# Seven products of quarters in place of eight in a final 512 x 1024 x 1024 projection, with three of the sums on GpSimd

## What was changed

The final projection is done in quarters: the merged operand and the weight are cut into 2 x 2 blocks (256 tokens x 512 and 512 x 512), and seven products of sums of blocks replace the eight plain ones, in Winograd's form of Strassen's scheme. Each product is two halves of 128 tokens, 12 matmuls each; three products add into a bank that holds an earlier one. VectorE makes the four sums of the merged blocks, one weight difference, all low parts, and adds every product to the quarters of `x_fin` that it belongs to. GpSimd makes the other three weight differences, each 128 x 2048 elements. ScalarE makes the high parts.

```diff
@@ sync
+            nc.sync.wait_ge(S["w_lo_done"], 2 * G_FIN - 1)
+            load_fin("w_landed0", b11, 0, 0)
+            nc.sync.wait_ge(S["pv"], 8)
+            load_fin("b12_landed", b12[:, :, :], 0, 1)
+            nc.sync.wait_ge(S["w_lo_done"], 2 * G_FIN)
+            load_fin("w_landed1", b21, 1, 1)
+            nc.sync.wait_ge(S["d_lo"], 7 * CHUNKS + 1)
+            nc.sync.wait_ge(S["pool_made"], 2)
+            load_fin("w_landed0", b11, 1, 0)
@@ gpsimd
+            gp.wait_ge(S["t_made"], 4 * CHUNKS + 1)
+            gp.wait_ge(S["w_landed0"], 16 * G_FIN)
+            gp.tensor_tensor(b12[:, :, :], b12[:, :, :], b11, ALU.subtract).then_inc(S["pool_made"], 1)
+            gp.wait_ge(S["pool_made"], 2)
+            gp.wait_ge(S["w_landed1"], 16 * G_FIN)
+            gp.wait_ge(S["tile_made"], T_BR + 8)
+            gp.tensor_tensor(f_two[:, :, :], b21, b12[:, :, :], ALU.subtract).then_inc(S["pool_made"], 1)
+            gp.wait_ge(S["pool_made"], 3)
+            gp.wait_ge(S["w_landed0"], 16 * G_FIN + 16)
+            gp.tensor_tensor(f_four[:, :, :], b11, f_two[:, :, :], ALU.subtract).then_inc(S["pool_made"], 1)
@@ vector
             for j in range(2 * KT):
                 n = T_BR + j
-                if j in (10, 12):
-                    split_lo(G_FIN, 1, (j - 10) // 2)
+                if j == KT + 1:
+                    v.wait_ge(S["w_landed1"], 16 * G_FIN)
+                    v.wait_ge(S["b12_landed"], 16 * CHUNKS + 16)
+                    v.tensor_tensor(w_sum[:, 1, 4:8], b21, b12[:, :, :], ALU.subtract).then_inc(S["t_made"], 1)
+                if j == KT + 3:
+                    fin_weight(1, 0, b11, 1)
+                if j == KT + 5:
+                    fin_weight(1, 1, w_sum[:, 1, 4:8], 2)
...
-                if j > KT:
-                    merged_low(j - KT - 1)
+                if j == KT + 3:
+                    v.wait_ge(S["merged"], 4)
+                    v.tensor_tensor(f_sum[:, 1], f11, f21, ALU.subtract).then_inc(S["op_made"], 1)
+                if j == KT + 4:
+                    fin_operand(0, f11, 1)
+                if j == KT + 6:
+                    fin_operand(1, f_sum[:, 1], 2)
+            def fin_add(u, i, j, bank):
+                x = x_last[u][i][j]
...
+                v.tensor_tensor(x, x, bank, ALU.add).then_inc(S["x_drained"], 1)
...
+            v.tensor_tensor(f21, f21, f22, ALU.add).then_inc(S["op_made"], 1)
+            fin_weight(0, 0, b11, 3)
+            fin_operand(2, f12, 3)
+            v.wait_ge(S["op_made"], 4 * CHUNKS + 2)
+            v.tensor_tensor(f_sum[:, 3], f21, f11, ALU.subtract).then_inc(S["op_made"], 1)
...
+            v.tensor_tensor(f11, f12, f_sum[:, 3], ALU.subtract).then_inc(S["op_made"], 1)
...
+            for u in range(2):
+                fin_add(u, 0, 0, FIN_X[u])
+            fin_weight(0, 1, f_two[:, :, :], 4)
+            fin_operand(3, f_sum[:, 3], 4)
+            for u in range(2):
+                fin_add(u, 1, 1, FIN_V[u])
+            fin_weight(1, 0, b12[:, :, :], 5)
+            fin_operand(0, f21, 5)
+            for u in range(2):
+                fin_add(u, 0, 0, FIN_W[u])
+            fin_weight(1, 1, f_four[:, :, :], 6)
+            fin_operand(1, f22, 6)
+            fin_operand(2, f11, 7)
+            fin_weight(0, 0, b21, 7)
...
@@ tensor
-            for g in range(2):
-                for t in range(TB):
-                    n = T_FIN + 4 * g + t
-                    made(project(G_FIN + g, (1 + g) % 2, n, t % 2, t, tokens=True,
-                                 ready=("mg_lo", 0) if g == 0 and t == 0 else None))
+            def fin_product(i, slot, half, operand, banks, start=True, stop=True):
+                t_.wait_ge(S["d_lo"], 7 * CHUNKS + i)
+                t_.wait_ge(S["a_lo"], 7 * CHUNKS + i)
+                for u in range(2):
+                    for k in range(4):
+                        for q, (w, x) in enumerate(((w_hi, f_hi), (w_hi, f_lo), (w_lo, f_hi))):
+                            mm = t_.matmul(banks[u], x[:, operand, k, P * u:P * (u + 1)], w[:, slot, 4 * half + k, :],
+                                           start=(start and k == 0 and q == 0), stop=(k == 3 and q == 2), skip_group_check=not start)
+                    mm.then_inc(S["res_made"], 1)
...
+            fin_product(1, 1, 0, 0, FIN_X)
+            fin_product(2, 1, 1, 1, FIN_V)
+            fin_product(3, 0, 0, 2, FIN_W)
+            t_.wait_ge(S["x_drained"], 8 + 2)
+            fin_product(4, 0, 1, 3, FIN_X, start=False)
+            t_.wait_ge(S["tile_free"], T_BR + 16)
+            fin_product(5, 1, 0, 0, FIN_Z)
+            t_.wait_ge(S["x_drained"], 8 + 4)
+            fin_product(6, 1, 1, 1, FIN_V, start=False)
+            t_.wait_ge(S["x_drained"], 8 + 10)
+            fin_product(7, 0, 0, 2, FIN_Z, start=False)
```

More of the change, by code:

```diff
@@ L234, in program @@
         og_lo = at("og_lo", 0, [P, KT, SEQ], F32R)
+        f_hi = at("f_hi", -32 * K, [P, 4, 4, 2 * P], F32R)
+        f_lo = at("f_lo", -16 * K, [P, 4, 4, 2 * P], F32R)
+        f_sum = at("f_sum", -16 * K, [P, 4, 4, 2 * P])
+        f_two = at("f_two", 0, [P, 4, 512])
+        f_four = at("f_four", 16 * K, [P, 4, 512])
+        (f11, f12), (f21, f22) = [[m_all[:, KT + 4 * j:KT + 4 * j + 4, 2 * P * i:2 * P * (i + 1)] for j in range(2)]
+                                  for i in range(2)]
+        x_last = [[[x_fin[:, 2 * i + u, 512 * j:512 * (j + 1)] for j in range(2)] for i in range(2)] for u in range(2)]
         x2_d = nc.dram_tensor("x2", [SEQ, DM], F32, kind="Internal").ap()
@@ L260, in program @@
         RES = (pa[:, 0:512], pa[:, 512:1024], pa[:, 1024:1536], pm[:, 1024:1536], pm[:, 0:512], pm[:, 512:1024])
+        FIN_X, FIN_V, FIN_W, FIN_Z = RES[0:2], RES[4:6], RES[2:4], (proj[:, 0], proj[:, 1])
         def out_bank(t):
@@ L468, in _, with load_fin @@
             load_up(CHUNKS)
-            with nc.sync.Fori(G_C + 1, N_GROUPS) as g:
+            with nc.sync.Fori(G_C + 1, G_FIN) as g:
                 for half in (0, 1):
                     load_half(g, half)
-            o_v, x_v = out.rearrange("(t p) d -> p t d", p=P), x_fin[:, :, :]
-            nc.sync.wait_ge(S["tile_free"], T_FIN + 4)
-            nc.sync.dma_start(o_v[:, :, 0:512], x_v[:, :, 0:512]).then_inc(S["out_stored"], 16)
-            for t in range(TB):
-                nc.sync.wait_ge(S["tile_free"], T_FIN + 5 + t)
-                nc.sync.dma_start(o_v[:, t, 512:1024], x_v[:, t, 512:1024]).then_inc(S["out_stored"], 16)
+            def load_fin(name, dst, i, j):
+                nc.sync.dma_start(dst.rearrange("p k n -> p (k n)"), wall[G_FIN + j, :, 4 * i:4 * i + 4, :]
+                                  .rearrange("p k n -> p (k n)")).then_inc(S[name], 16)
+            nc.sync.wait_ge(S["w_lo_done"], 2 * G_FIN - 1)
[7 more added lines that the diff above has]
+            load_fin("w_landed0", b11, 1, 0)
+            o_v, x_v = out.rearrange("(t p) d -> p t d", p=P), x_fin[:, :, :]
+            for count, i, j in ((6, 0, 0), (10, 1, 1), (16, 1, 0)):
+                nc.sync.wait_ge(S["x_drained"], 8 + count)
+                c = slice(512 * j, 512 * (j + 1))
+                nc.sync.dma_start(o_v[:, 2 * i:2 * i + 2, c], x_v[:, 2 * i:2 * i + 2, c]).then_inc(S["out_stored"], 16)
+            for u in range(2):
+                nc.sync.wait_ge(S["x_drained"], 8 + 17 + u)
+                nc.sync.dma_start(o_v[:, u, 512:1024], x_v[:, u, 512:1024]).then_inc(S["out_stored"], 16)
             nc.sync.wait_ge(S["out_stored"], 16 * 5)
@@ L545, in _ @@
             gp.affine_select(out=causal[:, 384:512], in_=causal[:, 384:512], compare_op=ALU.is_ge, fill=NEG,
-                             base=0, pattern=[[-1, P]], channel_multiplier=1).then_inc(S["causal_made"], 1)
+                             base=0, pattern=[[-1, P]], channel_multiplier=1).then_inc(S["pool_made"], 1)
             gp.wait_ge(S["rope"], 4 * 10)
@@ L1075, in _, with fin_weight, fin_operand @@
             merge_gates(range(4, 2 * KT))
[L1076 to L1083, removed]
+            def fin_weight(slot, half, src):
+                a.activation(w_hi[:, slot, 4 * half:4 * half + 4], src, ACT.Copy).then_inc(S["d_hi"], 1)
+            def fin_operand(slot, src):
+                a.activation(f_hi[:, slot], src, ACT.Copy).then_inc(S["a_hi"], 1)
+            a.wait_ge(S["w_landed0"], 16 * G_FIN)
+            a.wait_ge(S["tile_made"], T_BR + 8)
+            fin_weight(1, 0, b11)
+            a.wait_ge(S["t_made"], 4 * CHUNKS + 1)
+            fin_weight(1, 1, w_sum[:, 1, 4:8])
+            a.wait_ge(S["merged"], 4)
+            fin_operand(0, f11)
+            a.wait_ge(S["op_made"], 4 * CHUNKS + 1)
+            fin_operand(1, f_sum[:, 1])
+            a.wait_ge(S["w_landed0"], 16 * G_FIN + 16)
+            a.wait_ge(S["tile_made"], T_BR + 16)
+            fin_weight(0, 0, b11)
+            a.wait_ge(S["merged"], 8)
+            fin_operand(2, f12)
+            a.wait_ge(S["pool_made"], 3)
+            fin_weight(0, 1, f_two[:, :, :])
```

(103 more changed lines are left out.)

## The program it belongs to

```python
    merged = (jax.nn.sigmoid(m_a + b_merge[l, 0]) * (o_a @ w_branch_mla[l])
              + jax.nn.sigmoid(m_b + b_merge[l, 1]) * (o_b @ w_branch_dsa[l]))
    x = x + merged @ w_out[l]          # merged 512 x 1024, w_out 1024 x 1024
```

## Baseline

| | |
|---|---|
| time, median of 3 runs (1224.92 to 1225.07) | 1224.93 us |
| span of the profiled execution | 1223.2 us |
| TensorE matmuls busy | 1214.1 us, 99% of the span |
| VectorE busy | 782.1 us, 64% |
| ScalarE busy | 638.1 us, 52% |
| GpSimd busy | 72.9 us, 6% |
| chain that ended last, by engine | TensorE 92%, VectorE 7%, issue 1% |
| matmuls of the branch products and of the final projection | 192 and 192 |
| the stretches 1131.9 to 1175.8 and 1175.8 to 1219.7 us | TensorE busy 43.75 and 43.83 us |

### Its profile

How to read it: one execution, slowest core, us unless ns; L and a number is a source line. 1 busy time by engine, 2 the same in 40 slices (tenths; PEclk the granted TensorE clock), 3 DMA queues, 4 the chain that set the end, 5 groups by cost and what they waited for, 6 DMA issues and landing times.

```text
span 1223.2 us, 15539 instructions
## 1 busy us (share of the span) xinstructions
PE 1214.1 (99%) x5820; PEld 990.4 (81%) x5820; DVE 782.1 (64%) x1224; ACT 638.1 (52%) x928; POOL 72.9 (6%) x149
## 2 busy tenths in 40 slices
PE   8999999999999999999999999999999999999998
PEld 7888888888888888888888888888877777777887
DVE  7736543783565366569377474697679989656671
ACT  7645544663554463554444353565566556566720
POOL 2101110210111021000000000000000000000000
PEclk9999999999999999999999999999999999999999
DMA  5421322323132236314215224115213333635621
GB/s 214 137 86 37 112 69 77 103 77 103 43 112 69 78 103 213 117 35 141 100 35 199 76 79 161 35 53 206 93 46 125 132 115 112 233 104 181 241 70 69
DMA packets 25622, 134.21 MB, mean 110 GB/s; under 512 B 3352, under 2 KB 3528, under 8 KB 12768
## 3 DMA queue, kind: packets, MB, share of 16 engines
q1 hardware_dynamic: 16224, 107.14, 25.4%
q0 software_dynamic: 4736, 16.90, 3.9%
q10 hardware_dynamic: 4608, 9.44, 2.0%
HBM read 121.92 MB, written 11.55 MB: 109 GB/s over the span
## 4 chain that ended last, share of the span: by engine, by line
PE 92%; DVE 7%; issue 1%; ACT 1%; POOL 0%; DVEq 0%; POOLq 0%; ACTq 0%
PE proj L316 64%; PE proj L1892 7%; PE pm L1892 3%; PE pa L1892 3%; PE pm L1797 2%; PE pa L1808 1%; DVE w_lo L289 1%; PE pa L2087 1%; PE pa L1769 1%; PE pm L1779 1%; DVE idx L1513 1%; PE proj L1818 1%; PE pa L1818 1%; PE pa L2067 1%; PE pa L1788 1%
## 5 line engine op out<-in xcount | busy, mean ns | idle before, releaser
L316 PE MATMUL proj<-h_hi,w_hi 128*128 128x512 f32 (+1 forms) x840 | 328.7, 391 | 0.0
L316 PE MATMUL proj<-h_hi,w_lo 128*128 128x512 f32 (+1 forms) x840 | 323.8, 386 | 0.0
L316 PE MATMUL proj<-h_lo,w_hi 128*128 128x512 f32 (+1 forms) x840 | 323.6, 385 | 0.0
L289 DVE TENSOR_TENSOR w_lo<-w_raw,w_hi 128x2048 fp32r<-128x2048 f32 x84 | 191.5, 2289 | 52.6 <-ACT w_hi L283 52.2
L283 ACT ACTIVATE w_hi<-w_raw 128x2048 fp32r<-128x2048 f32 x84 | 159.9, 1913 | 70.0 <-PE proj L1892 44.2
L316 PEld LDWEIGHTS proj<-h_hi,w_hi 128*128 128x128 f32 x840 | 157.8, 188 | 35.4 <-issue 5.0
L316 PEld LDWEIGHTS proj<-h_hi,w_lo 128*128 128x128 f32 x840 | 157.8, 188 | 32.1
L316 PEld LDWEIGHTS proj<-h_lo,w_hi 128*128 128x128 f32 x840 | 157.9, 188 | 31.4 <-issue 1.0
L316 PE MATMUL proj<-w_hi,h_hi 128*128 128x512 f32 (+1 forms) x288 | 112.8, 391 | 0.4 <-issue 0.4
L316 PE MATMUL proj<-w_lo,h_hi 128*128 128x512 f32 (+1 forms) x288 | 111.7, 388 | 0.0
L316 PE MATMUL proj<-w_hi,h_lo 128*128 128x512 f32 (+1 forms) x288 | 111.5, 387 | 0.0
(11 more groups left out here) (459 smaller groups left out, 2094.6 us busy)
## 6 DMA issues: line engine op xcount, KB each, us to landing
w_raw<-in_wall SPq DMA_DIRECT2D x92, 1024.0 KB, 5.0
b<-in_wall SPq DMA_DIRECT2D x8, 1024.0 KB, 6.0
gates<-gate_st ACTq DMA_DIRECT2D x24, 256.0 KB, 2.0
m_all<-gates POOLq DMA_DIRECT2D x2, 1280.0 KB, 6.9
x_res<-in_x ACTq DMA_DIRECT2D x4, 512.0 KB, 5.0
bc<-gate_rows POOLq DMA_DIRECT2D x8, 256.0 KB, 3.5
x_res<-in_x POOLq DMA_DIRECT2D x4, 512.0 KB, 4.2
x<-x_res POOLq DMA_DIRECT2D x2, 1024.0 KB, 4.5
```

What stands on the lines that cost most here:

```text
L289: nc.vector.tensor_tensor(w_lo[:, slot, 4 * half:4 * half + 4, :], w_raw[:, half], w_hi[:, slot, 4 * half:4 * half + 4, :], ALU.subtract)\
L316: mm = nc.tensor.matmul(proj[:, bank, 0:cols] if tokens else proj[:, bank, toks], lhsT, rhs, start=(k == 0 and q == 0), stop=(k == kts - 1 ...
```

## Timing with the edit

Run time stayed within half a per cent, up by 0.20%.

The kernel became slower: 1227.36 us, the median of 17 runs (1227.10 to 1227.77), against 1224.90 us for the kernel before in 17 runs beside them. That is 2.46 us more; the ratio is 1.0020, with a 95% interval from 1.0014 to 1.0026. The profiled span grew from 1223.2 to 1225.5 us.

A forecast was written before the change was run, and what follows sets the result against it. TensorE sets the end, but VectorE, through at about 1206 plus 11.4 us of GpSimd exclusion, delays product seven to 1217.6, ending 1223.1 against 1219.6, 3.5 us longer. Forecast 1228.2 us, range 1219.8 to 1230.0.

The forecast's parts named there:

- TensorE's saving: Final projection at the end: seven products of 24 matmuls, 168 in place of 192, 38.3 us, 5.5 us less.
- VectorE alone keeps up: From about 1160 to product seven: VectorE's 46 us of work ends at about 1206, before 1209.4; kernel about 1220.
- One GpSimd subtraction costs about 4.5 us: GpSimd's weight differences: two inputs over 2048 elements, estimated by doubling a copy's 0.776 us per 704 elements.
- Each holds VectorE for 3.8 us: GpSimd's three subtractions exclude VectorE, less 0.69 us of PSUM work that slips in: 3 x 3.8 = 11.4 us.
- a VectorE multiplication from PSUM to slip in beside each: During each GpSimd subtraction, 0.69 us of VectorE's PSUM work goes on, which shortens the hold.
- VectorE's slack of about 3 us: Before product seven: VectorE alone is through at about 1206, while TensorE wants the product at 1209.4.
- product seven starts at 1217.6: Last product of the final projection: starts after VectorE's lost 11.4 us, ends at 1223.1 against 1219.6, 3.5 us longer.
- The sum: VectorE's work up to product seven, through at about 1206, plus 11.4 us of exclusion, sets that product's start.
- the branch products wait early for VectorE: Branch products, before the final projection: they wait for VectorE, a reason given for the slower 1228.2 us.
- and the last ones again: Last products of the final projection: they too wait for VectorE, second half of the reason for 1228.2 us.
- The way to the other side: VectorE's short gaps or a sharing port hide GpSimd's work: 1220.0 us; chance of faster by over 0.2% 0.29.

## Review

### Why the prediction was right

The forecast was 1228.2 us, 3.3 us slower; 1227.36 us was measured, 2.46 us slower. The main cause is the one it named: each of GpSimd's three subtractions of two SBUF operands shut VectorE out of such sums while it ran. Three adds of 0.69 us took 4.61, 4.34 and 4.38 us, 11.3 us of standing in all. With the three subtractions left out and everything else kept, the kernel took 1219.61 us; with GpSimd as long busy, but filling memory without reading it, 1219.52 us. Whether the change is more than 0.2% slower, which the forecast gave a chance of 0.53, the runs leave open: the ratio is 1.0020, and its interval goes from 1.0014 to 1.0026.

Point by point:

- **TensorE's saving, forecast as 24 matmuls of 0.228 us, 5.5 us.** It came, in full. With GpSimd's sums left out, the seven products took 38.3 us (1176.3 to 1214.6) where the eight tiles had taken 43.8, and the kernel took 5.15 us less than the old one beside it (1219.61 against 1224.76).
- **VectorE alone keeps up, and the time would be about 1220.** Right: all but 0.3 us of TensorE's 5.5 us came through in the same run, in which VectorE had every one of its new sums and low parts to make. That work was not quite free: the branch products took 0.6 us longer than before, and a tail behind the last add that was 0.4 us shorter gave back most of it.
- **One GpSimd subtraction costs about 4.5 us, doubled from a copy with one input.** They took 4.61 and 4.90 us; the third 6.61 us, with the wait for a VectorE instruction in it. The Trainium skill, "GPSIMD Engine Reference", "Performance versus the Vector engine", gives 4497 ns for an add of this size; the trace here has 4612 for the one that waited least.
- **Each holds VectorE for 3.8 us, 11.4 us for three.** 11.3 us were measured. The forecast took a VectorE multiplication from PSUM to slip in beside each, and it did, at 0.69 us. The Trainium skill, "SBUF — State Buffer", "Who interferes with whom", states that a VectorE instruction with two SBUF inputs contends with a GpSimd instruction that reads SBUF, and not with one that only writes; the two runs with subtractions and with fills bear out both halves.
- **VectorE's slack of about 3 us swallows part of it, and product seven starts at 1217.6.** It started at 1216.94, but by another path, so that the closeness is in part luck. The sum let TensorE wait for VectorE at product seven. In the trace TensorE waited for nothing there: the last of the VectorE adds that had to come first ended at 1214.99, some 2 us before. The delay was there long before. The branch products ended 7.1 us later than in the kernel without GpSimd's sums (product one began at 1183.39, not at 1176.33), and product four waited another half microsecond for its low part, at 1200.34; from there the last four products ran without a gap. The forecast's reason, that the branch products wait early for VectorE "and the last ones again", was right in its first half, and in its second only for product four. The sum came out near because VectorE had hardly a gap from 1157.9 to 1218.6, so that it mattered little at which of its waits TensorE met the lost time; that is argued from the timeline, and no run tried it.
- **The size, 3.5 us in the sum, 3.3 us in the forecast and 2.46 measured.** The sum as it is written, 1206 + 11.4, gives 1217.4 and not 1217.6, which is the 0.2 us between the first two. Product seven started 0.7 us earlier than 1217.6, and the stretch from the end of the last add to the end of the span, which the forecast kept as it was, was 2.39 us where it had been 2.78. That shorter stretch goes with the seven products: it was 2.40 us with GpSimd's sums left out, 2.45 us with VectorE making them, and 2.78 us in the kernel before with idle subtractions; its cause is open. VectorE itself was through 2.6 us earlier than the sum had it, for which a reason can be argued: the sum added up durations of VectorE's instructions, but these overlap a little; the next instruction starts 2.20 us after a subtraction of 2.29 us began.

The way to the other side that the forecast gave, 1220.0 us if the two engines could share, is near what the kernel does when GpSimd writes and does not read (1219.52 us).

### What to carry to other kernels

Work given to an idle engine is not free where it shuts the busy one out. In this kernel a float32 subtraction of 128 x 2048 took VectorE 2.29 us; on GpSimd it took 4.6 us and kept VectorE from its own two-operand sums for 3.7 of them, so beside a VectorE with hardly a gap it was better made by VectorE itself (1222.35 against 1227.36 us). In a profile, look for one instruction among its equals that is several times as long as they are, and for "issue" behind it on the chain: the blocked VectorE was counted as busy here.

### What the runs showed of the hardware that had not been expected

GpSimd does not need a gap in VectorE's queue to get its turn. In the kernel before with three idle subtractions, VectorE's next subtraction started at 1163.22, before the add ahead of it had ended (1163.29), and GpSimd still went first; the VectorE instruction of 0.68 us took 5.02. GpSimd's subtraction had started at 1162.89, 0.33 us earlier, so this fits a turn by order of arrival; no run tests the order.

The stall had a second price on TensorE. In the change the bank that a branch tile needed came free late, and TensorE did nothing from 1169.1 to 1173.26. After that its granted clock was half (1.2 GHz), for 3.1 us, as the stretches of the trace after the change show (stretch, length, busy us and instructions of each engine, granted clock, share of DMA, GB/s):

```profile
1162.00:1169.10 7.10, 5.64 (x24) 4.03 (x22) 7.07 (x3) 0.14 (x1) 7.02 (x2) 1.00 0.01 2
1169.10:1173.26 4.16, 0.00 (x0) 0.00 (x0) 4.12 (x4) 0.00 (x0) 0.76 (x1) 0.99 0.00 0
1173.26:1176.40 3.14, 3.14 (x7) 2.48 (x8) 3.07 (x4) 2.12 (x2) 0.00 (x0) 0.50 0.80 269
...
1178.50:1180.30 1.80, 1.80 (x9) 1.33 (x8) 1.80 (x2) 0.00 (x0) 1.80 (x1) 1.00 0.00 0
```

Matmuls in that stretch followed each other after 0.43 us, and after 0.23 us on either side of it. Seven of them lost 1.4 us. This was hidden here, as far as the timeline shows: the last branch tile could not start before VectorE freed its bank at 1180.46, and it started at 1180.51, so that a faster TensorE would have stood there instead.
